# Two modulation units on GpSimd, the last dense feed-forward tile by token block, and an earlier modulation of block 0

## The diff under test

- The eight VectorE steps of units 23 and 24 become GpSimd's: for each half, one multiplication of 128x2048 by the broadcast chunk of `cond`, then adds of 128x512. Unit 25 of VectorE waits for them. The loads of unit 24 stand one and two weight halves earlier, and the transposes of 23 and 24 stand together behind the second pair of `columns`.
- The loop over feed-forward tiles is one shorter. The last tile is done by token block: block 0's gate and up, the tile before added for block 0, block 1's gate and up, the last tile added for block 0, and then block 1's two sums. Its high and low parts have a place of their own (`lT_hi`, `lT_lo`).
- On VectorE block 0's modulation for the keys and values stands in front of block 1's gated sum; the first two quarters of the key/value weights are split between the last tile and the norm.

```diff
--- before.py
+++ after.py
@@ -146,6 +146,9 @@
...
+        lT_hi = ra(1024, 2, S)
+        lT_lo = ra(1536, 2, S)
...
@@ -248,7 +251,7 @@
...
         f_ht_ok = sem("f_ht_ok"); f_hgT_done = sem("f_hgT_done"); f_hg32a_ok = sem("f_hg32a_ok")
-        f_hg32b_ok = sem("f_hg32b_ok"); f_hgh_ok = sem("f_hgh_ok"); f_hgl_ok = sem("f_hgl_ok")
+        f_hgh_ok = sem("f_hgh_ok"); f_hgl_ok = sem("f_hgl_ok")
         fg_sum_ok = sem("fg_sum_ok"); fu_sum_ok = sem("fu_sum_ok"); fe_sa_ok = sem("fe_sa_ok"); fe32_ok = sem("fe32_ok")
...
@@ -256,6 +259,7 @@
...
         rows_done = sem("rows_done"); rows_a = sem("rows_a"); rows_b = sem("rows_b"); rr_ok = sem("rr_ok")
+        in0_done = sem("in0_done")
         o_ok = sem("o_ok"); stored = sem("stored")
...
@@ -405,7 +409,7 @@
...
             halves += [(sb_w_out[0], h, t * TW) for h in range(2) for t in range(2)]
-            ada_after = {0: (22, 0), 1: (22, 1), 3: (23, 0), 4: (23, 1), 6: (24, 0), 8: (24, 1), 10: (25, 0), 11: (25, 1),
+            ada_after = {0: (22, 0), 1: (22, 1), 3: (23, 0), 4: (23, 1), 5: (24, 0), 6: (24, 1), 10: (25, 0), 11: (25, 1),
                          13: (26, 0), 14: (26, 1)}
...
@@ -516,6 +520,19 @@
...
+            for u in (23, 24):
+                a = acc[:, u % 2, :]
+                pool.wait_ge(acc_red, u - 1)
+                for h in range(2):
+                    pool.wait_ge(ada_in[h], 16 * (u + 1))
+                    part = ada[:, h, :].rearrange("p (t n) -> p t n", t=4)
+                    steps.link(pool.tensor_tensor(part, part, cond[:, 4 * h:4 * h + 4].unsqueeze(2).to_broadcast([P, 4, TW]),
+                                                  ALU.mult))
+                    for t in range(1 - h, 4):
+                        pool.wait_ge(ada_step, 8 * u + (4 * h + t if h or t > 1 else 0))
+                        pool.tensor_tensor(a, part[:, 0, :] if h == 0 and t == 1 else a, part[:, t, :],
+                                           ALU.add).then_inc(ada_step, 2 if h == 0 and t == 1 else 1)
...
@@ -663,6 +680,7 @@
...
                         last.then_inc(w_used, 1)
+                return last
...
@@ -786,28 +804,46 @@
...
-            def ff_two(i, m):
+            def ff_one(i, m, o):
+                c = U_FF + 2 + 3 * o
+                ff_in(c, m, 2 * i + (1 + o))
+                pe.wait_ge(mod_ok, 2 * i + (13 + o))
+                reduce_ada(13 + o, 3, i)
+                ff_out(c + 2, m, 2 * i + o, isinstance(i, int) and i == 0 and o == 0, False)
+                ff_T(2 * i + (1 + o))
+            def ff_last_T(b):
+                pe.wait_ge(fg_ok, FT + b)
+                for c in range(2):
+                    last = pe.transpose(ps[:, 2, c * S + b * P:c * S + (b + 1) * P], f_g[:, b, c * P:(c + 1) * P],
+                                        ident[:, :])
+                last.then_inc(fT_done, 1)
+            for o in range(2):
+                ff_one(0, 0, o)
+            with pe.Fori(0, 3) as k:
                 for o in range(2):
-                    c = U_FF + 2 + 3 * o
-                    ff_in(c, m, 2 * i + (1 + o))
-                    pe.wait_ge(mod_ok, 2 * i + (13 + o))
-                    reduce_ada(13 + o, 3, i)
-                    ff_out(c + 2, m, 2 * i + o, isinstance(i, int) and o == 0, False)
-                    ff_T(2 * i + (1 + o))
-            ff_two(0, 0)
-            with pe.Fori(0, 4) as k:
-                ff_two(k + 1, k + 1)
+                    ff_one(k + 1, k + 1, o)
+            ff_one(4, 4, 0)
+            pe.wait_ge(fg_ok, FT - 1)
+            block_half(U_FF + 29, 0, 0, 0, 1)
+            block_half(U_FF + 29, 1, 0, 0, 1).then_inc(in0_done, 1)
+            pe.wait_ge(mod_ok, 22)
+            reduce_ada(22, 3)
+            pe.wait_ge(fTl_ok, FT - 1)
+            block_rows(U_FF + 31, fT_hi, fT_lo, 0, 0, 4, False, False)
+            ff_last_T(0)
+            block_half(U_FF + 29, 0, 1, 1, 1)
+            block_half(U_FF + 29, 1, 1, 1, 1)
             pe.wait_ge(fTl_ok, FT)
-            block_rows(U_FF + 32, fT_hi, fT_lo, 0, 0, 4, False, True).then_inc(y_ok, 1)
-            block_rows(U_FF + 32, fT_hi, fT_lo, 0, 1, 6, False, True)
+            block_rows(U_FF + 32, lT_hi, lT_lo, 0, 0, 4, False, True).then_inc(y_ok, 1)
+            ff_last_T(1)
+            block_rows(U_FF + 31, fT_hi, fT_lo, 0, 1, 6, False, False)
+            pe.wait_ge(fTl_ok, FT + 1)
+            block_rows(U_FF + 32, lT_hi, lT_lo, 0, 1, 6, False, True)
+            transpose_x(2, 0)
             pe.wait_ge(mod_ok, 23)
-            reduce_ada(23, 3)
-            transpose_x(2, 0)
-            pe.wait_ge(mod_ok, 24)
...
@@ -862,7 +898,7 @@
...
                 pe.wait_ge(ada_step, 8 * (u + 1))
-                bank = (2, 2, 3)[u - 24]
+                bank = (2, 3, 2, 3)[u - 23]
                 for c in range(4):
...
@@ -917,10 +953,11 @@
...
             columns(U_KV + 4, 0, 4, 4, 3, hq_hi, hq_lo)
+            reduce_last(23)
+            reduce_last(24)
             pe.wait_ge(kq_ev, 1)
...
             scores(0)
-            reduce_last(24)
             columns(U_KV + 6, 1, 2, 6, 2, hT_hi, hT_lo)
...
@@ -1453,17 +1490,42 @@
...
-            with act.Fori(0, 5) as k:
+            def ff_one(o, k):
+                c, j = U_FF + 2 + 3 * o, 2 * k + (1 + o)
+                split_quarters(c, k, 5, 8)
+                ff_act(j, c + 2, k)
+                split_quarters(c, k, 8, 11)
+                ff_high(j)
+            def ff_last_act(b):
+                act.activation(f_sa[:, b, :], ps[:, b, 0:FW], ACT.Silu).then_inc(fsa_ok, 1)
+            def ff_last_high(b):
+                act.wait_ge(fT_done, FT + b)
+                tok = slice(b * P, (b + 1) * P)
+                act.activation(lT_hi[:, :, tok], ps[:, 2, :].rearrange("p (c s) -> p c s", c=2)[:, :, tok],
+                               ACT.Copy).then_inc(fTh_ok, 1)
+            with act.Fori(0, 4) as k:
                 for o in range(2):
-                    c, j = U_FF + 2 + 3 * o, 2 * k + (1 + o)
-                    split_quarters(c, k, 5, 8)
-                    ff_act(j, c + 2, k)
-                    split_quarters(c, k, 8, 11)
-                    ff_high(j)
-            split_quarters(U_KV, 0, 3, 4)
+                    ff_one(o, k)
+            ff_one(0, 4)
+            split_quarters(U_FF + 31, 0, 1, 2)
+            act.wait_ge(in0_done, 1)
+            act.wait_ge(fg_ok, FT - 1)
+            ff_last_act(0)
+            ff_last_high(0)
+            split_quarters(U_FF + 31, 0, 2, 4)
+            act.wait_ge(w_used, before_half(U_FF + 31))
+            ff_last_act(1)
+            split_quarters(U_KV, 0, 0, 2)
+            ff_last_high(1)
             root_table()
             root_mean_square(2, 0)
-            split_quarters(U_KV, 0, 4, 5)
+            split_quarters(U_KV, 0, 2, 5)
             modulate(2, 2, 0, KVM + SH, U_KV - 2)
...
@@ -1787,6 +1849,8 @@
...
                         dve.wait_ge(acc_red, u - 1 + 2 * k)
+                    if kc == 0 and u == 25:
+                        dve.wait_ge(ada_step, 8 * u)
                     if kc % 4 == 0:
...
@@ -2024,38 +2088,59 @@
...
-            def ff_two(i):
+            def ff_one(o, i):
+                c, j = U_FF + 2 + 3 * o, 2 * i + (1 + o)
+                woven(c, i, (5, 8), 14 + o, (0, 4), i)
+                ff_product(j)
+                mod_out(13 + o, 3, i)
+                woven(c, i, (8, 11), 14 + o, (4, 6), i)
+                ff_low(j)
+                ada_steps(14 + o, 6, 8, i)
+            def ff_last_product(b):
+                dve.wait_ge(fsa_ok, FT + b)
+                v.tensor_tensor(f_g[:, b, :], ps[:, b, FW:2 * FW], f_sa[:, b, :], ALU.mult).then_inc(fg_ok, 1)
+            def ff_last_low(b):
+                dve.wait_ge(fTh_ok, FT + b)
+                tok = slice(b * P, (b + 1) * P)
+                v.tensor_tensor(lT_lo[:, :, tok], ps[:, 2, :].rearrange("p (c s) -> p c s", c=2)[:, :, tok],
+                                lT_hi[:, :, tok].bitcast(f32), ALU.subtract).then_inc(fTl_ok, 1)
+            with dve.Fori(0, 4) as k:
+                steps.enter(k, 2)
                 for o in range(2):
-                    c, j = U_FF + 2 + 3 * o, 2 * i + (1 + o)
-                    woven(c, i, (5, 8), 14 + o, (0, 4), i)
-                    ff_product(j)
-                    mod_out(13 + o, 3, i)
-                    woven(c, i, (8, 11), 14 + o, (4, 6), i)
-                    ff_low(j)
-                    ada_steps(14 + o, 6, 8, i)
-            with dve.Fori(0, 5) as k:
-                steps.enter(k, 2)
-                ff_two(k)
-                steps.leave(5)
+                    ff_one(o, k)
+                steps.leave(4)
+            ff_one(0, 4)
+            split_quarters(U_FF + 31, 0, 1, 2)
+            dve.wait_ge(fT_done, FT - 1)
+            ff_last_product(0)
+            ff_last_low(0)
+            mod_out(22, 3)
+            split_quarters(U_FF + 31, 0, 2, 4)
+            ff_last_product(1)
             scale_col(2, KVM + SC, V_KVN, 15)
...
```

(23 more changed lines are left out.)

## What the kernel has to compute

```python
def modulate(h, shift, scale):
    return h * (1.0 + scale[:, None, :]) + shift[:, None, :]

def swiglu(h, w_in, w_out):
    a, b = jnp.split(h @ w_in, 2, axis=-1)
    return (jax.nn.silu(a) * b) @ w_out

    cond = jax.nn.silu(c)
    for i in range(DEPTH):
        mod = cond @ ada_w[i] + ada_b[i]
        sh_m, sc_m, g_m, sh_f, sc_f, g_f = jnp.split(mod, 6, axis=-1)
        h = modulate(rms_norm(x, norm_mix[i]), sh_m, sc_m)
        y = ...                      # retention (i = 0) or stick_breaking (i = 1)
        x = x + g_m[:, None, :] * y
        h = modulate(rms_norm(x, norm_ff[i]), sh_f, sc_f)
        y = ...                      # swiglu (i = 0) or moe_swiglu (i = 1)
        x = x + g_f[:, None, :] * y
        if i == N_A - 1:
            kv_mod = cond @ kv_ada_w + kv_ada_b
            sh_kv, sc_kv = jnp.split(kv_mod, 2, axis=-1)
            hk = modulate(rms_norm(x, kv_norm), sh_kv, sc_kv)
            kv = (hk @ kv_w).reshape(B, S, 2, SB_HEADS, SB_DH)
    return rms_norm(x, final_norm)
```

## Where the time went without the edit

| | before |
|---|---|
| median of 3 runs | 1578.75 us (1575.92 to 1579.68) |
| profiled execution, its own time | 1581.18 us |
| its span in the trace | 1579.4 us |
| mean granted TensorE clock | 0.984 |
| TensorE matmuls busy | 1517.9 us (96%) |
| VectorE busy | 1426.5 us (90%) |
| ScalarE busy | 1071.2 us (68%) |
| GpSimd busy | 61.8 us (4%) |

### Its profile

How to read it: one execution, slowest core, us unless ns; L and a number is a source line. 1 busy time by engine, 2 the same in 40 slices (tenths; PEclk the granted TensorE clock), 3 DMA queues, 4 the chain that set the end, 5 groups by cost and what they waited for, 6 DMA issues and landing times.

```text
span 1579.4 us, 22626 instructions
## 1 busy us (share of the span) xinstructions
PE 1517.9 (96%) x7189; PEld 1254.8 (79%) x7189; DVE 1426.5 (90%) x1652; ACT 1071.2 (68%) x1242; POOL 61.8 (4%) x47
## 2 busy tenths in 40 slices
PE   4999998999989999999999999999999999999997
PEld 4788776788869867788888888888888888888875
DVE  6989999778888777999999999999999999999997
ACT  2544445443447556888788888877888887887875
POOL 0222300000000110000000000000000000000000
PEclk8999999999989999999999999999999999999999
DMA  9987777788867242999999999999999999999993
GB/s 324 344 286 251 257 268 246 259 308 313 298 219 259 102 142 101 331 387 390 346 386 384 375 361 382 381 359 379 387 364 365 388 380 356 378 394 349 376 367 142
DMA packets 235121, 500.98 MB, mean 317 GB/s; under 512 B 9744, under 2 KB 40640, under 8 KB 235072
## 3 DMA queue, kind: packets, MB, share of 16 engines
q1 hardware_dynamic: 233904, 500.29, 86.8%
q10 hardware_dynamic: 1168, 0.07, 0.1%
HBM read 499.28 MB, written 1.05 MB: 317 GB/s over the span
## 4 chain that ended last, share of the span: by engine, by line
PE 76%; DVE 12%; DMA 5%; issue 5%; ACT 2%; DVEq 0%; SPq 0%; ACTq 0%
PE ps L535 21%; PE ps L537 21%; PE ps L536 21%; DMA ada<-in_ada_w 4%; DVE w_lo L1777 4%; DVE acc L1796 3%; PE ps L1059 1%; PE ps L1120 1%; PE ps L1060 1%; PE ps L823 1%; PE ps L825 1%; PE ps L827 1%; PE ps L1080 1%; PE ps L1082 1%; DMA ada<-in_kv_ada_w 0%
## 5 line engine op out<-in xcount | busy, mean ns | idle before, releaser
L1777 DVE TENSOR_TENSOR w_lo<-raw,w_hi 128x1024 fp32r<-128x1024 f32 x834 | 989.7, 1233 | 47.5 <-ACT w_hi L1309 39.7
L1309 ACT ACTIVATE w_hi<-raw 128x1024 fp32r<-128x1024 f32 x834 | 850.7, 1056 | 188.7 <-PE ps L537 162.2
L535 PE MATMUL ps<-w_hi,RA 128*128 128x512 f32 x1352 | 536.6, 397 | 7.1 <-DVE w_lo L1777 3.6
L537 PE MATMUL ps<-w_hi,RA 128*128 128x512 f32 x1352 | 527.5, 390 | 0.0
L536 PE MATMUL ps<-w_lo,RA 128*128 128x512 f32 x1352 | 526.6, 390 | 0.0
L535 PEld LDWEIGHTS ps<-w_hi,RA 128*128 128x128 f32 x1352 | 254.0, 188 | 60.8 <-DVE w_lo L1777 5.7
L537 PEld LDWEIGHTS ps<-w_hi,RA 128*128 128x128 f32 x1352 | 253.9, 188 | 54.2
L536 PEld LDWEIGHTS ps<-w_lo,RA 128*128 128x128 f32 x1352 | 254.3, 188 | 51.0 <-issue 0.7
L535 PE MATMUL ps<-w_hi,hT_hi 128*128 128x512 f32 x400 | 161.2, 403 | 9.9 <-DVE hT_lo L1843 4.3
L536 PE MATMUL ps<-w_lo,hT_hi 128*128 128x512 f32 x400 | 158.0, 395 | 0.0
L537 PE MATMUL ps<-w_hi,hT_lo 128*128 128x512 f32 x400 | 158.0, 395 | 0.0
(11 more groups left out here) (336 smaller groups left out, 1251.0 us busy)
## 6 DMA issues: line engine op xcount, KB each, us to landing
raw<-in_moe_w_in SPq DMA_DIRECT2D x224, 1024.0 KB
raw<-in_moe_w_out SPq DMA_DIRECT2D x112, 1024.0 KB
ada<-in_ada_w SPq DMA_DIRECT2D x46, 1024.0 KB, 7.4
raw<-in_ff_w_in SPq DMA_DIRECT2D x44, 512.0 KB
raw<-in_ret_w_in SPq DMA_DIRECT2D x16, 1024.0 KB
raw<-in_ff_w_out SPq DMA_DIRECT2D x11, 1024.0 KB
raw<-in_ret_w_in SPq DMA_DIRECT2D x16, 512.0 KB
raw<-in_ret_w_out SPq DMA_DIRECT2D x8, 1024.0 KB
```

The costliest lines, as they stand in the source:

```text
L535: pe.matmul(out, a_hi, b_hi, start=first, stop=False)
L537: return pe.matmul(out, a_lo, b_hi, start=False, stop=last)
L1309: act.activation(w_hi[:, cn % RING, cols], raw[:, cn % RAW, cols], ACT.Copy).then_inc(hi_done, 1)
L1777: v.tensor_tensor(w_lo[:, cn % RING, cols], raw[:, cn % RAW, cols], w_hi[:, cn % RING, cols].bitcast(f32), ALU.subtract).then_inc(lo_done, 1)
```

## Timing with the edit

Slower: a run takes 0.66% more time than it did.

| | before | changed |
|---|---|---|
| median of 6 runs each | 1578.33 us (1575.92 to 1579.68) | 1589.16 us (1586.12 to 1590.25) |
| ratio to before | | 1.0066, 95% interval 1.0053 to 1.0079 |
| profiled execution: own time, span | 1581.18, 1579.4 us | 1589.84, 1588.1 us |
| VectorE busy | 1426.5 us | 1429.7 us |
| GpSimd busy | 61.8 us | 100.8 us |

The account below looks back on a forecast made before the run. TensorE was taken to set the time almost everywhere, with gains only where it idles or is slowed; 3.1 + 0.7 + 2.4 - 2.0 = 4.2 us, plus some tenths in attention, gave 1574.0 us, range 1568.5 to 1579.5.

Parts of the forecast that it names:

- GpSimd's units cost little: From about 445 us on, GpSimd needs some 16 us a unit, 32 us for both, with results needed near 500 us.
- The rival: At the seam GpSimd and VectorE slow each other by half and reductions stall TensorE: about 1584 us; slower had 0.11.
- The first two waits should go, 3.1 us: End of dense feed-forward: TensorE's waits of 1.4 us (tile's low part) and 1.9 us (block 0's normalized rows) vanish.
- Block 1's transposes wait some 2 us: At the seam: block 1's sum starts about 2.5 us later, so its transposes wait, a price of 2.0 us.
- The clock may hold: First key/value matmuls after the third wait: less idleness keeps the clock up, 12 matmuls by 0.20 us, 2.4 us gained.
- The 4.2 us that the new order was to gain: End of dense feed-forward: net gain of 3.1 + 0.7 + 2.4 - 2.0 us, the 0.7 from a shorter third wait.

## Looking back

### Why the prediction was wrong

The main cause: GpSimd's two units ran from 440 to 483 us, exactly over the seam, and in that time VectorE's operations on SBUF waited for GpSimd's to end, and GpSimd's for VectorE's. With the two units back on VectorE and everything else as changed, the time fell from 1589.2 to 1577.0 us; with GpSimd work of the same shapes added to the kernel before, which nobody waits for, it rose from 1578.7 to 1599.2 us.

- **"GpSimd's units cost little."** This step failed. Some 32 us were forecast, 42 measured (the multiplications as forecast, the adds 1.8 us each instead of 1.08), and they were done at 483 us, well ahead of their use at 511 us. What was left out is that they are paid for on VectorE. A quarter's low part took 2.23 us instead of 1.22, a block's normalizing 2.73 instead of 0.75, the low part of a modulated half block 1.28 instead of 0.69, and the two scales of 8 columns 1.69 on average instead of 0.16 (one was held for 3.2 us, the other not). Over the seam that is 7 x 1.01 + 2 x 1.98 + 4 x 0.59 + 2 x 1.53, about 16.5 us. The 16 steps that VectorE gave up are worth 13.9 us (154.1 + 13.1 before, 141.2 + 12.1 after). The net is near what the profile shows: VectorE was busy 3.2 us longer, not 13.9 us shorter.
- **How it waits.** A multiplication on GpSimd ended at 475.87 us, and the normalizing that VectorE had begun at 472.52 ended at 476.42, 3.90 us where it takes 0.75 alone: it stood for most of the time that GpSimd worked, and ended 0.55 us behind it. Operations whose large operand lay in PSUM kept their 0.40 and 1.21 us. A sum of two inputs in SBUF that VectorE began at 454.75 kept its 1.23 us; there GpSimd's add, begun at 454.93, was the one that waited (2.2 us instead of 1.29). The Trainium skill, page "SBUF — State Buffer", section "Who interferes with whom", states that VectorE and GpSimd share a pair of SBUF ports, that a VectorE operation with two SBUF inputs or in a two-port mode contends with a GpSimd operation that reads SBUF, and that the second to issue blocks fully until the first is through. The trace agrees, in the ends above, in the operations from PSUM that were spared, and in the sum that had begun first. Normalizing has one large input in SBUF; that it runs in a two-port mode no view shows.
- **The rival had the right mechanism and too small a chance.** The prediction's strongest way to the other side was that the two engines slow each other by half, for 1584 us; it had a part of a chance of 0.11. The stretch was 1.8-fold for quarters and 3.6-fold for normalizing. Its other half was that the reductions of the two units stall TensorE. GpSimd did not cause that: it was done 28 us before them. But their new, late place did, by 1.6 us, with the units on GpSimd or on VectorE.
- **"The first two waits should go, 3.1 us."** These were TensorE's waits for the low part of a feed-forward tile and for block 0's normalized rows. In the changed kernel they did not go: 1.4 became 1.7 us, and 1.9 became 2.8. The first waits for an operation that stood on VectorE behind the scale of 8 columns that was held for 3.2 us. For the second the forecast had some 6 us of block 1's matmuls cover a chain of 5.0 us from block 0's gated sum to its transposes; the chain had grown to 8.6 us. With the units back on VectorE the step was right: 0.4 us was left of the first wait, and none is listed before block 0's transposes.
- **"Block 1's transposes wait some 2 us."** This price of the new order came out at 5.0 us in the changed kernel, where its normalizing took 3.9 us; 1.1 us with the units on VectorE.
- **"The clock may hold."** The forecast counted on 2.4 us from 12 matmuls that no longer run at the lower clock. It did not hold: behind the wait for block 0's modulation 12 matmuls still took 0.43 us each in the changed kernel, and 7 more behind the wait for block 1's normalizing, the pace of the level of 1.2 GHz, where 0.23 us is that of 2.4 GHz. The granted clock was 0.72 from 460 to 470 us and 0.67 from 470 to 480, after TensorE had been busy 7.64 us of the 10 before and then 4.88 of 10. With the units on VectorE only six matmuls were that slow.
- **The 4.2 us that the new order was to gain.** At the seam they are there once GpSimd is silent: 42.6 us instead of 47.3, 4.7 us less. They do not all reach the end. Unit 23's transposes now stand behind the second pair of column matmuls, and unit 25 on VectorE waits for them, 6.3 us in the changed kernel and 4.1 us with the units on VectorE; in both TensorE then waits 1.6 us for unit 24's sum, a wait that the kernel before does not have. With VectorE doing both units the kernel is at 0.9993 of before (0.9981 to 1.0006), with unit 23 reduced earlier besides at 0.9964 (0.9950 to 0.9977): so the late reduction took away part of the gain, 3.8 us by the medians against before, 1.6 us by TensorE's waits. The traces of these two show the same 123.6 and 123.5 us from columns to router, because in the second the wait is gone but matmuls took 1.5 us longer, at a granted clock of 0.97 instead of 0.99; why it was lower there stays open. In the changed kernel itself that stretch was 4.1 us longer than before, 1.8 us of it idle time of TensorE and 2.3 us longer matmuls at 0.97.

### What to carry to other kernels

Elementwise work moved from a busy VectorE to an idle GpSimd isn't free even when nobody waits for its result: while GpSimd runs, a VectorE operation on SBUF that starts second may first wait out the GpSimd operation, so long GpSimd operations hurt most where VectorE is on the chain (the longest waits here stood behind multiplications of 128x2048; shorter ones in their place were not tried). Such a wait shows as a longer operation and not as idle time, so compare the mean time of one operation between the two kernels. Before such a move, look at what VectorE does in that window: operations from PSUM were not held up here, quarters, normalizing and even tiny scales were. A new order and a new engine are best timed apart; here one hid the gain of the other.

### What the runs showed of the hardware

- A VectorE operation of 8 columns, 0.16 us alone, took 3.2 us beside a GpSimd multiplication of 128x2048, and the next one like it, begun when GpSimd was through, 0.15 us: the wait goes by what is left of GpSimd's operation, not by VectorE's own length.
- It works both ways: three GpSimd adds of 128x512 beside a two-input sum and two quarters of VectorE took 2.2 us each, one that began with no such neighbour 1.29 us. The sum, which had begun first, kept its 1.23 us.
- 41 us of GpSimd work that nobody used cost 20.5 us of the kernel's time.
